# A hybrid DeltaNet and dilated-attention block: the first norm inside the main segment, gates in batches, and transposes moved from TensorE to the DMA queues

### What does this kernel compute?

```python
h = rms_norm(x, norm1_w)
dq, dk, dv, dz, db, da, aq, ak, av, ga, gb = split(h @ w_in)
# mixer A: gated DeltaNet
q, k, v = silu(causal_conv4(dq, dk, dv)); q, k = l2norm(q) * 128**-0.5, l2norm(k)
beta = sigmoid(db); g = -exp(a_log) * softplus(da + dt_bias)      # g: log-decay
o_a = gated_delta_rule(q, k, v, g, beta)   # by chunks; needs (I + A)^-1 of each chunk
o_a = rms_norm(o_a, dn_norm_w) * silu(dz); y_a = o_a @ w_proj_a
# mixer B: rotary, 3 groups of 4 heads, (window, dilation) = (128,1), (512,4), (2048,16)
o_g, lse_g = dilated_window_attention(rope(aq), rope(ak), av)
o_b = sum(softmax(lse over groups) * o_g); y_b = o_b @ w_proj_b
x = x + (sigmoid(ga) * y_a + sigmoid(gb) * y_b) @ w_out
h2 = rms_norm(x, norm2_w)
x = x + (silu(h2 @ w_gate) * (h2 @ w_up)) @ w_down
out = rms_norm(x, final_norm_w)
```

### Which lines change?

The two barriers go. The first norm now runs in the same segment as the streams, with four input buffers laid over the attention's space, so that the attention's tiles inherit the users of that space (`heir`); its root is taken by a GpSimd power instead of a ScalarE square root. The gates are worked out in three batches (chunks 0 to 3, 4 to 15, 16 to 31), as soon as the tiles of each are there. DMA transposes take the place of TensorE transposes (and of the copies out of PSUM behind them) for k, v, the inverse's iterate `IQ`, the probabilities of passes 0 to 4, the joins and the second norm; the mixer's outputs go to memory untransposed and are transposed when they are read. The norm weight of mixer A goes into `w_proj_a`. In the last pass q and k are transposed on TensorE instead. A step's product with v is put one step later (`attn_v`). The scheduler's cost of a DMA transpose goes from 4.0 to 2.7 us, of other DMAs from 4.0 us + bytes/80e3 to 2.0 us + bytes/150e3.

```diff
+BATCHES = ((0, 4), (4, 12), (16, 16))
 def DMAT(P, out, in_, reads=(), writes=()):
-    P.emit("sp", lambda e: e.dma_start_transpose(out=out, in_=f2(in_)), ..., cost=4.0)
+    P.emit("sp", lambda e: e.dma_start_transpose(out=out, in_=f2(in_)), ..., cost=2.7)
+def DMAT2(P, out, in_, reads=(), writes=()):
+    P.emit("sp", lambda e: e.dma_start_transpose(out=out, in_=in_), ..., cost=3.5)
...
-        phase1(k, k.x, k.norm1_w, lambda tt: k.hT[:, :, tt * 128:(tt + 1) * 128], hTk, 32, 0)
-            P.barrier()
+        k.A.off = k.hT_end
+        phase2a(k)
...
+    for i in range(32):
+        tile(i)
+        if i == 1:
+            consts()
+        for bt, (n0, nb) in enumerate(BATCHES):
+            if i == n0 + nb - 1:
+                gates(bt, n0, nb)
...
-    P.barrier()
-    A.off = shared_end
+    phase1(k, mhalf, ngc, egc, edl, qbeta, egl)
...
-                TRN(P, psk[:, c * 128:(c + 1) * 128], kT[:, c * C:(c + 1) * C], k.ident_b[:], ...)
+            DMAT(P, kbg, kT.rearrange("p (a b) -> p a b", a=NCB), reads=[kk_], writes=[K_("kbg")])
+            DMAT(P, vb, vT.rearrange("p (a b) -> p a b", a=NCB), reads=[vk_], writes=[K_("vb")])
...
-                TRN(P, psq[:, c * C:(c + 1) * C], IP[:, c, :], k.ident_b[:], ...)
-            CPY(P, "act", f2(IQ), psq[:, 0:C4], writes=[K_("IQ")], excl=pk_)
+            DMAT(P, IQ, IP, reads=[K_("IP")], writes=[K_("IQ")])
...
-                TRN(P, psT[:, c * 128:(c + 1) * 128], on[:, c, :], k.ident_b[:], ...)
-            TS(P, "dve", o_, psT[:, 0:C4], dnwh[:, 0:1], None, ALU.mult, ...)
-            DMA(P, "sp", k.oaT_d[h, :, t0:t0 + 512], o_, ...)
+            DMA(P, "sp", bass.AP(k.o_d.tensor, t0 * D + h * 128, [[D, 128], [128 * D, NCB], [1, 128]]), on, ...)
...
+    P.heir("t_", P.keys("p1xt", "p1xn", "g_"))
...
-        DMAT(P, qkT[:, sl, :, :], tm, reads=[tk + "r", tk + "s"], writes=["t_qkT%d" % sl, tk])
+        if J >= 5 * NT:
+            ... # 4 TRN and one copy
+        else:
+            DMAT(P, qkT[:, sl, :, :], tm, reads=[tk + "r", tk + "s"], writes=["t_qkT%d" % sl, tk])
...
+        if J < 5 * NT:
+            DMAT(P, PT[sb][:, 0:2 * nw, :], Pf[:, 0:2 * W]..., reads=["t_P%d_0" % sb, "t_P%d_1" % sb], ...)
+        else:
+            ... # TRN and copy, as before
...
         if J > 0:
             attn(J - 1)
+        if J > 1:
+            attn_v(J - 2)
...
-            TRN(P, pt[:, h * 128:(h + 1) * 128], obm[:, h, :], k.ident_b[:], ...)
+        DMAT(P, obt[b % 2][:, :, tt * 128:(tt + 1) * 128], obm, ...)
...
-        DMA(P, "sp", oa, k.oaT_d[:, :, t0:t0 + 512].rearrange("h p t -> p h t"), ...)
+        for tt in range(4):
+            DMAT2(P, oa[:, :, tt * 128:(tt + 1) * 128], k.o_d[t0 + tt * 128:t0 + (tt + 1) * 128, :], ...)
...
-                TRN(P, pb[:, kc * 128:(kc + 1) * 128], xn[:, kc * 128:(kc + 1) * 128], k.ident_b[:], ...)
-            CPY(P, "act", hT[:, :, tok:tok + 128], pb.rearrange("p (a b) -> p a b", a=8), ...)
+            DMAT2(P, hT[:, :, tok:tok + 128], xn, reads=["xn3"], writes=["hT%d" % ti_])
```

More of the change, by code:

```diff
@@ L98, in emit, with heritage, heir, users @@
         return ins
-    def seed(self, new, old):
+    def heritage(self, key):
+        for prefix, users in self.heirs:
+            if key.startswith(prefix):
+                return list(users)
+        return []
+    def heir(self, prefix, old):
+        self.heirs.append((prefix, self.users(old)))
+    def seed(self, new, old):
+        users = self.users(old)
+        for k in new:
+            assert k not in self.bufs, k
+            self.bufs[k] = [None, list(users)]
+    def users(self, old):
         users = {}
@@ L109, in seed @@
                 users[id(r)] = r
-        for k in new:
-            assert k not in self.bufs, k
-            self.bufs[k] = [None, list(users.values())]
+        return list(users.values())
     def keys(self, *prefixes):
@@ L516, in build_program @@
     return nc, k
[L518 to L539, removed]
-        for kc in range(8):
[L541 to L544, removed]
@@ new lines, in phase1, with consts, tile, gates @@
+def phase1(k, mhalf, ngc, egc, edl, qbeta, egl):
+    P = k.P
+    psf, hT = k.psf, k.hT
+    C = CH
+    A = k.A.part(k.off_att - 144, 6048 + 144)
+    xt = [A.alloc(128, (D,), F32) for _ in range(4)]
+    xn = [A.alloc(128, (D,), BF16) for _ in range(2)]
+    wbd = A.alloc(128, (8, 16), BF16)
+    bd_m = A.alloc(C, (256,), F32)
+    tb_m = A.alloc(C, (128,), F32)
+    g_m = A.alloc(C, (128,), F32)
+    egct = A.alloc(128, (C,), BF16)
+    tri = A.alloc(C, (C,), F32)
+    um = A.alloc(C, (C,), F32)
+    dtb = A.alloc(C, (8,), F32)
+    nA = A.alloc(C, (8,), F32)
+    DMA(P, "sp", k.nw_bc, bass.AP(k.norm1_w.tensor, 0, [[0, 128], [1, D]]), writes=["p1nw"])
+    wload(k, wbd, k.w_in, OFF["db"], 16, 8, "g_wbd")
+    def consts():
+        DMA(P, "sp", tri, k.c_tri, writes=["g_tri"])
+        DMA(P, "sp", um, k.c_u, writes=["g_u"])
+        DMA(P, "sp", nA, bass.AP(k.a_log.tensor, 0, [[0, C], [1, 8]]), writes=["g_nA"])
+        DMA(P, "sp", dtb, bass.AP(k.dt_bias.tensor, 0, [[0, C], [1, 8]]), writes=["g_dtb"])
+        ACTV(P, nA, nA, AF.Exp, reads=["g_nA"], writes=["g_nA"])
+        TS(P, "dve", nA, nA, -1.0, None, ALU.mult, reads=["g_nA"], writes=["g_nA"])
+    def tile(i):
+        s = i % 4
+        z = i % 2
+        xk, nk = "p1xt%d" % s, "p1xn%d" % z
+        DMA(P, "sp", xt[s], k.x[i * 128:(i + 1) * 128, :], writes=[xk])
+        ACTV(P, xn[z], xt[s], AF.Square, reads=[xk], writes=[nk, "p1ss%d" % i], accum_out=k.stat2[:, i:i + 1])
+        TS(P, "dve", k.stat[:, 32 + i:33 + i], k.stat2[:, i:i + 1], 1.0 / D, EPS, ALU.mult, ALU.add, reads=["p1ss%d" % i], writes=["p1ms%d" % i])
+        TT(P, "pool", k.stat[:, i:i + 1], k.stat[:, 32 + i:33 + i], mhalf[:, 0:1], ALU.pow, reads=["p1ms%d" % i, "mhalf"], writes=["p1rs%d" % i])
+        STT(P, "dve", xn[z], xt[s], k.stat[:, i:i + 1], k.nw_bc, ALU.mult, ALU.mult, reads=[xk, "p1rs%d" % i, "p1nw"], writes=[nk])
+        pb, pk_ = psf[6 + z][:, :].bitcast(BF16), ["psf%d" % (6 + z)]
+        for kc in range(8):
+            TRN(P, pb[:, kc * 128:(kc + 1) * 128], xn[z][:, kc * 128:(kc + 1) * 128], k.ident_b[:], reads=[nk, "ident_b"], excl=pk_)
+        CPY(P, "dve" if z else "act", hT[:, :, i * 128:(i + 1) * 128], pb.rearrange("p (a b) -> p a b", a=8), writes=["hT%d" % i], excl=pk_)
+    def gates(bt, n0, nb):
+        GW = 8 * nb
+        for n in range(nb):
+            for kc in range(8):
+                MM(P, psf[6][0:C, n * 16:n * 16 + 16], hT[:, kc, (n0 + n) * C:(n0 + n + 1) * C], wbd[:, kc, :],
+                   start=(kc == 0), stop=(kc == 7), reads=["g_wbd", "hT%d" % (n0 + n)], excl=["psf6"])
+        bd = bd_m[:, 0:16 * nb]
+        CPY(P, "act", bd, psf[6][0:C, 0:16 * nb], writes=["g_bd"], excl=["psf6"])
+        bv = bd.rearrange("p (n h) -> p n h", h=16)
+        bd_b = bv[:, :, 0:8].rearrange("p n h -> p h n")
+        bd_a = bv[:, :, 8:16].rearrange("p n h -> p h n")
+        tb = tb_m[:, 0:GW].rearrange("p (h n) -> p h n", h=8)
+        g2 = g_m[:, 0:GW]
+        g = g2.rearrange("p (h n) -> p h n", h=8)
+        ns = slice(n0, n0 + nb)
+        ACTV(P, tb, bd_b, AF.Exp, reads=["g_bd"], writes=["g_tb"], scale=-1.0)
+        TT(P, "dve", g, bd_a, bc_inner(dtb, nb), ALU.add, reads=["g_bd", "g_dtb"], writes=["g_g"])
+        ACTV(P, g, g, AF.Exp, reads=["g_g"], writes=["g_g"])
+        ACTV(P, tb, tb, AF.Ln, reads=["g_tb"], writes=["g_tb"], bias=1.0, scale=1.0)
+        ACTV(P, g, g, AF.Ln, reads=["g_g"], writes=["g_g"], bias=1.0, scale=1.0)
+        ACTV(P, tb, tb, AF.Exp, reads=["g_tb"], writes=["g_tb"], scale=-1.0)
+        TS(P, "dve", qbeta[:, :, ns], tb, 0.25, None, ALU.mult, reads=["g_tb"], writes=["qbeta%d" % bt])
+        TT(P, "dve", g, g, bc_inner(nA, nb), ALU.mult, reads=["g_g", "g_nA"], writes=["g_g"])
+        ps, pk_ = psf[7], ["psf7"]
+        MM(P, ps[0:C, 0:GW], tri, g2, reads=["g_tri", "g_g"], excl=pk_)
+        MM(P, ps[:, 128:128 + GW], k.ones_f[0:C, :], g2, reads=["ones_f", "g_g"], excl=pk_)
+        MM(P, ps[0:C, 256:256 + GW], um, g2, reads=["g_u", "g_g"], excl=pk_)
+        MM(P, ps[0:GW, 384:512], g2, tri, reads=["g_tri", "g_g"], excl=pk_)
+        hv = lambda o: ps[:, o:o + GW].rearrange("p (h n) -> p h n", h=8)
+        gct = bd_m[0:GW, 0:128]
+        ACTV(P, gct, ps[0:GW, 384:512], AF.Copy, reads=["g_bd"], writes=["g_bd"], excl=pk_)
+        ACTV(P, egct[0:GW, :], ps[0:GW, 384:512], AF.Exp, writes=["g_egct"], excl=pk_)
+        ACTV(P, ngc[:, :, ns], hv(0), AF.Copy, writes=["ngc%d" % bt], excl=pk_, scale=-1.0)
+        ACTV(P, egc[:, :, ns], hv(0), AF.Exp, writes=["egc%d" % bt], excl=pk_)
+        ACTV(P, edl[:, :, ns], hv(256), AF.Exp, writes=["edl%d" % bt], excl=pk_)
+        ACTV(P, egl[:, :, ns], hv(128), AF.Exp, writes=["egl%d" % bt], excl=pk_)
+        r0 = 8 * n0
+        DMA(P, "sp", k.gcT_d[r0:r0 + GW, :], gct, reads=["g_bd"], writes=["gcT_d%d" % bt])
```

(98 more changed lines are left out.)

83 lines of the change are left out of this document (23 added, 60 removed).

### What did one profiled run look like?

The page is one execution under the profiler, slowest core; times in us unless marked ns, Lnnn a source line. Parts: engine busy times, 40 slices in busy tenths (PEclk is TensorE's granted clock), DMA queues, the critical chain, the costliest instruction groups (busy, mean ns, idle before and its releaser), DMA issues.

```text
span 3352.9 us, 62881 instructions; the slowest of 8 cores (3340.1 to 3352.9 us)
## 1 busy us (share of the span) xinstructions
PE 3128.3 (93%) x24664; PEld 2006.6 (60%) x25090; DVE 1803.6 (54%) x4136; ACT 1580.3 (47%) x4183; POOL 895.7 (27%) x1221
## 2 busy tenths in 40 slices
PE   4599999999999999999995899999898999999998
PEld 3388888777777777777773444444443444444443
DVE  6266777777877778787842565565211212222212
ACT  6256666676666666677752433333211312212211
POOL 0333434444454445444422111121211000000000
PEclk9999999999999999999997999999999999999999
DMA  6722426322351217212339444333576253445422
GB/s 210 83 57 57 85 59 88 64 54 52 63 79 53 54 48 92 53 49 52 60 75 190 119 143 141 111 124 120 98 126 98 82 88 77 111 63 113 88 43 83
DMA packets 347577, 293.85 MB, mean 88 GB/s; under 512 B 178576, under 2 KB 310288, under 8 KB 347280
## 3 DMA queue, kind: packets, MB, share of 16 engines
q1 hardware_dynamic: 225232, 210.44, 22.8%
q0 software_dynamic: 122048, 79.37, 17.9%
HBM read 276.23 MB, written 67.70 MB: 103 GB/s over the span
## 4 chain that ended last, share of the span: by engine, by line
PE 85%; DMA 6%; ACT 3%; DVE 3%; issue 1%; POOL 1%; SPq 0%; DVEq 0%; POOLq 0%; ACTq 0%
PE psf L379 82%; PE psf L382 3%; ACT arena L385 2%; DMA arena<-arena 2%; DMA arena<-w_in 2%; DVE arena L407 1%; ACT arena L390 1%; DVE arena L416 1%; DMA arena<-x 1%; POOL arena L407 1%; DMA arena<-w_down 0%; DVE arena L439 0%; DMA oaT_d<-arena 0%; DMA arena<-gcT_d 0%; POOL arena L424 0%
## 5 line engine op out<-in xcount | busy, mean ns | idle before, releaser
L379 PE MATMUL psf<-arena 128*128 128x128 bf16 (+3 forms) x21647 | 3033.7, 294 | 124.1 <-ACT arena L385 41.9
L379 PEld LDWEIGHTS psf<-arena 128*128 128x128 bf16 x22034 | 1834.0, 103 | 1181.9 <-ACT arena L385 50.7
L407 DVE TENSOR_TENSOR arena<-psf,arena 128x128 f32<-128x128 f32 (+3 forms) x944 | 470.7, 522 | 867.5 <-PE psf L379 708.8
L407 POOL TENSOR_TENSOR arena<-arena 128x512 f32<-128x512 f32 (+4 forms) x704 | 644.1, 927 | 900.0 <-DVE arena L416 419.9
L385 ACT ACTIVATE arena<-psf 128x512 f32<-128x512 f32 (+2 forms) x755 | 418.2, 575 | 875.8 <-PE psf L379 722.9
L390 ACT CAST arena<-psf 128x512 bf16<-128x512 f32 (+1 forms) x896 | 469.5, 545 | 332.8 <-PE psf L379 326.4
L416 DVE SCALAR_TENSOR_TENSOR arena<-arena,psf 128x512 bf16<-128x512 f32 (+2 forms) x640 | 339.2, 545 | 195.9 <-PE psf L379 144.1
L385 ACT ACTIVATE arena<-arena 128x128 bf16<-128x128 f32 (+4 forms) x583 | 271.0, 488 | 311.2 <-DVE arena L407 172.9
L407 DVE TENSOR_TENSOR arena<-arena,psf 128x512 bf16<-128x512 bf16 (+1 forms) x640 | 327.7, 522 | 151.1 <-PE psf L379 146.4
L382 PE MATMUL psf<-ident_b,arena 128*128 128x128 bf16 x2348 | 271.5, 230 | 54.7 <-DVE arena L416 21.7
L390 ACT COPY arena<-psf 128x256 f32<-128x256 f32 (+3 forms) x468 | 225.2, 491 | 166.1 <-PE psf L382 117.6
(11 more groups left out here) (36 smaller groups left out, 656.6 us busy)
## 6 DMA issues: line engine op xcount, KB each, us to landing
arena<-w_gate_up POOLq DMA_DIRECT2D x40, 1024.0 KB, 13.4
arena<-x SPq DMA_DIRECT2D x64, 512.0 KB, 6.1
ob_d<-arena SPq DMA_DIRECT2D x192, 130.0 KB, 1.9
arena<-ob_d SPq DMA_DIRECT2D x32, 780.0 KB, 4.3
arena<-gcT_d SPq DMA_DIRECT2D x64, 256.0 KB, 3.5
x_d<-arena SPq DMA_DIRECT2D x32, 512.0 KB, 2.9
arena<-x_d SPq DMA_DIRECT2D x32, 512.0 KB, 4.0
out<-arena SPq DMA_DIRECT2D x32, 512.0 KB, 2.9
```

Source lines behind the costliest of these rows:

```text
L379: P.emit("pe", lambda e: e.matmul(out, lhsT=lhsT, rhs=rhs, start=start, stop=stop), reads=reads, excl=excl, cost=c)
L407: P.emit(eng, lambda e: e.tensor_tensor(out=out, in0=in0, in1=in1, op=op), reads=reads, writes=writes, excl=excl, cost=c)
```

### How fast was the old version?

| what | value |
|---|---|
| time, median of 3 | 3355.8 us (lowest 3352.75) |
| profiled execution, its own time | 3354.45 us |
| its span on the slowest core | 3352.9 us |
| TensorE busy | 3128.3 us (93%) |
| VectorE / ScalarE / GpSimd busy | 1803.6 / 1580.3 / 895.7 us |
| TensorE transposes in all (line 382) | 2348, mean 230 ns |
| DMA transposes (q and k) | 192, median 2.5 us from issue to landing |
| DMA queues, share of 16 engines' span | 22.8% (SyncE's), 17.9% (GpSimd's) |
| chain that ended last, by engine | PE 85%, DMA 6%, ACT 3%, DVE 3% |

### Did it help?

The kernel now needs 0.81% more time.

The kernel became slightly slower: the ratio of its time to that of before is 1.0081, 95% interval 1.0052 to 1.0110, some 27 us more, where 3200 us had been forecast. The executions that it rests on took 3378.3 to 3383.8 us, against 3352.8 and 3355.8 us before. (Some executions of either kernel ran with one die at a lower clock; they are left out of every ratio here.)

What follows compares the result with a forecast made beforehand. The prediction took TensorE to be the limit in the main segment, starved at both ends. 3355.8 - 105 (transposes) - 60 (start) - 35 (last pass) + 45 (late DMA transposes) = 3201 us; predicted 3200 us, between 3115 and 3280 us.

Steps and rivals of the forecast that it cites:

- 105 less 45: All moved transposes: 105 us gained from TensorE work that goes, less 45 us charged for late DMA transposes.
- some 105 us: Whole kernel: 1966 TensorE transposes go, 128 come; 1838 at some 57 ns of a full engine save about 105 us.
- I charge 45 us: Main segment's DMA transposes: a dozen weight switches at 3 us each, some 10 us for shorter slack, about 45 us back.
- The rival that was named: Main segment: TensorE's fixed order meets late transposes, 64 units lose 4 us each, 256 us, giving 3410 us; no separate chance.
- 60 of the 88 idle us at the start: First 180 us: streams start after four tiles and first gates, attention still waits for the norm; 60 us back.
- 35 us in the last pass: Last pass: q and k no longer wait for DMA, weight loads still bound the merge's start; 35 of 42.7 us back.

### Why was the prediction wrong?

The forecast was 3200 us, a gain of 155 us; the kernel became 0.8% slower (ratio 1.0081, interval 1.0052 to 1.0110), some 27 us. The main cause: in the main segment the 352 DMA transposes of k, v, the inverse's iterate and the probabilities cost 85 us, as much as the TensorE transposes before them had cost, or more. With these four left out altogether the kernel stood at 0.9828 of the time before, 85 us below the changed kernel (some 12 us either way); with them back on TensorE, and the product with v back in its own step, at 1.0021, 65 us above the kernel without them. A gain of 60 us, 105 less 45, had been forecast from all the transposes moved. The second cause is the merge, for which the forecast had no cost: one wrong cost in the scheduler lost 21 us there.

- *"TensorE is the limit in the main segment, so time comes back as its work goes, some 105 us."* This held as far as it could be tried. The 1326 transposes of k, v, iterate and probabilities are worth 76 us at 57 ns each, and a kernel with none of them, nor the DMA transposes in their place, was 65 us faster than one with them on TensorE (0.9828 against 1.0021). What failed is what was put in their place.

- *"Some 510 transposes pass SyncE in the main segment, about 600 us of issuing: room enough, but in order; I charge 45 us."* This is the step that failed. Occupancy was right (608 us for the 487 transposes issued between 200 and 1680 us on one core, 829 us with everything in the queue, of 1480 us), but room in a queue is not the price. Against the 45 us charged stand the 85 us by which the kernel without the 352 new ones is faster. On one core TensorE's waits between 200 and 1680 us rose from 15 to 99 us, and its busy time fell by the same 84 us (1462.6 to 1378.8): the program fixes TensorE's order, and a tile that comes late stops what is behind it. With the transposes left out the waits were 57 us, with them back on TensorE 20 us. The rival that was named, 64 units losing 4 us each at the iterate, 256 us, overshot; its mechanism, TensorE's fixed order meeting late tiles, is what the waits show, though not for the iterate in particular.

- *What makes the tiles late.* Three single causes were tried and none is it. A third staging buffer took away VectorE's wait for the attention's stores and left the time where it was (1.0063). Issuing the plain transfers from ScalarE left it too (1.0060). In both, TensorE came to wait directly for transposes (42.5 and 37.7 us on one core each) and its waits summed to 95 to 100 us as ever. The scheduler's old, longer DMA costs were 100 us slower, since the streams ran ahead and left the attention to run alone. What is left is argued and not shown: the transposes' own time, 1.2 us of issue each in one queue, up to four or more in a row, and 2.5 us to land. The scheduler does not know of the first part: it books 0.1 us of SyncE's queue for any DMA, before and after the change, and no run corrected that. How much of the 85 us is issue and how much landing, and how it divides between the streams and the attention, was not tried and stays open.

- The Trainium skill, DMA: Bandwidth & Descriptors, section "Issuing engines are not separate DMA queues", puts the DMAs that SyncE and ScalarE issue on the same DMA engines. What was measured agrees: with the plain transfers issued by ScalarE, the transposes landed no sooner, in 3.0 us in the median instead of 2.5.

- *Not in the sum at all: TensorE's clock.* The mean granted clock of the slowest core went from 0.989 to 0.967; between 600 and 1500 us from 1.00 to 0.98, and in one core's merge from 0.99 to 0.96. These means mix two levels, 1.2 and 2.4 GHz. An estimate from these rows: 0.02 of the 828 us that TensorE is busy between 600 and 1500 us is at most 17 us, 0.03 of the 465 us in the merge at most 14 us. With the transposes back on TensorE the clock of one core between 200 and 1680 us was 1.00, against 0.99 in the changed kernel, so the lower clock goes with the waits; what either costs by itself no run separates.

- *"60 of the 88 idle us at the start come back."* By columns of useful matmuls done at 200 us, 30 us came back on one core, not 60. On the slowest core the first unit's output left 88 us earlier (204 instead of 292 us), but the first attention step 55 us later (201 instead of 145 us). The forecast said that the attention would still wait for the whole norm, and undersized that: its tiles lie in the norm's space, and its mask, loaded there after the norm, took 15.6 us to land, 10.6 us of which TensorE waited. On the other core the lead was used up by 1000 us, where 7 us were left.

- *"35 us in the last pass."* On one core the lead went from 8 to 27 us over the pass, a gain of 19 us; on the slowest core no lead was left at its end. TensorE's longest wait there is 26.2 us on the slowest core, beside 19.2 us before: q and k no longer wait, but the first transposing loads of mixer A's outputs, 22.6 us of issuing beside the weights, hold up the attention's stores in the same queue.

- *Not in the sum as a cost: the merge.* The mixer's outputs are now transposed as they are read, 4.6 us to land after four issues of 1.3 us, and the second norm by DMA from a single buffer. The forecast counted only the TensorE work that goes. On one core the lead of 27 us turned into a lag of 3 us from the last attention step to the end, and the last 900 us hold as many columns of matmuls as before (2076 and 2071 thousand), so the loss lies ahead of the FFN's steady part. TensorE waits for the output load at seven blocks (30.9 us), because the scheduler took it for 3.5 us: with that cost alone set to 14 us these waits were gone and the kernel stood at 1.0019, 21 us faster (some 12 us either way). At the end of the merge a transpose of the second norm took 13.7 us beside the FFN's first weights.

So on this core the start's 30 us and the last pass's 19 us met a main segment that gave back most of the start's lead and a merge that lost 30 us. The slowest core, which sets the time, had lost some 27 us more by the end of the last pass: there it stood where it had stood before (1884 us), and the whole 29 us of its longer span came behind that.

The forecast and the changed kernel are 182 us apart. An estimate of the parts from the numbers above: some 51 us in the main segment (85 in place of 45, and 65 in place of 76), 30 us at the start, 16 us in the last pass on one core, and 58 us between the 29 us that the other 512 TensorE transposes, at 57 ns, had been counted to gain and the 29 us that the slowest core lost behind its last attention step. That makes 155 us; where the other 27 us lie is open, and the wider spread of the cores is in them.

### What carries over to other kernels?

A transpose moved here from a full in-order engine to a DMA queue was paid in lateness, not in occupancy. Such a move can be priced by a kernel that leaves the transposes out: what it is faster by is what they cost where they are. When removing one wait leaves the time and the sum of TensorE's waits unchanged, look at what the next wait names. In a list-scheduled kernel the costs of new transfers are part of the change, for order and for the balance between independent chains: one wrong cost (3.5 us for a load that takes about 10, an estimate from four issues of 1.3 us and 4.6 us to land) was worth 21 us here.

### What did the runs show of the hardware?

A DMA transpose of 128 x 512 bf16 inside the core took 1.2 us of the issuing queue and 2.5 us to land in the median, against 57 ns a piece for the four TensorE transposes it stands for. A transposing load of 128 x 1024 from memory took 1.3 us of the queue in the median, but four of them beside streaming weights took 22.6 us. The cores also spread more: their spans lie within 12.8 us of each other before (3340.1 to 3352.9) and within 28 us after (3354.2 to 3382.2), with the same program on each, and the time is that of the slowest. Most of the spread lies inside the pairs 0 and 1, 2 and 3, 4 and 5, 6 and 7: one core of each pair is 6 to 10 us slower than the other before and 16 to 28 us after. It stays at 23 to 28 us with the main segment's transposes left out and at 20 to 23 us with them back on TensorE, so they are not what makes it; what does was not tried.
